# The mixer of a two-layer hybrid decoder: entered on splits of the un-normed rows, with weight columns stationary for the step sizes and the conv taps and SSD prologue in another order

## What was changed

**Entry.** `pre_norm(l, 1)` now writes gained, un-normed splits into HH, and DVE's `low_gained` into HL, inside `post_norm`; unit 0 of `w_in` runs by arrival on them, with the squares summed beside it, and unit 1 too. XN, XH and XL are made meanwhile, and units 2 to 7 use them. The results of units 0 and 1 (f of group 0) are multiplied by RINV on DVE (`first_projected`) into a new tile FS, from which ACT takes the sigmoids. The step sizes come behind unit 1 with the 16 weight columns stationary and XN moving (8 products of 320 columns), are copied to DTR and turned back by three small transposes ahead of unit 3.

**Turns and taps.** V's third turn comes behind the first scores; K's three turns have a bank each. The older taps of the first conv tiles run on DVE behind the head loop of group 1. ACT makes tap 3 of the other tiles before gate 0. Unit 7 of group 1's projections is split over places 14 and 15, the first half between the two rounds of selection matmuls. ACT loads the table of Ln and Exp before the last head's square.

**Mamba and output.** z units 2 and 3, the transposes of CS and the conv's Silus stand in another order; the squares are added on DVE first, so that four ones products are left of sixteen; Ln and Exp on ACT take the place of Sqrt and RECIPROCAL.

```diff
 HALVES = (((0, 0),), ((0, 1),), ((1, 0),), ((1, 1),), ((2, 0),), ((2, 1),), ((3, 0),), ((3, 1),), ((4, 0),), ((4, 1),), ((5, 0),), ((5, 1),),
-          ((6, 0),), ((6, 1),), ((7, 0), (7, 1)))
+          ((6, 0),), ((6, 1),), ((7, 0),), ((7, 1),))
...
-            for n, c in enumerate(CHUNKS[i]):
+            to, ready = (HH, ah_ready) if i == 1 else (XH, xh_ready)
+            for n, c in enumerate(ENTRY):
                 x_of(l, i, n)
-                if i != 1:
-                    for k in (2 * c, 2 * c + 1):
-                        q = copy(XH[:, k], X[:, k], gain(l, 2 * i, k))
-                    q.then_inc(xh_ready.sem, 1)
+                for k in (2 * c, 2 * c + 1):
+                    q = copy(to[:, k], X[:, k], gain(l, 2 * i, k))
+                q.then_inc(ready.sem, 1)
                 nc.scalar.activation(SQ[:, 2 * c:2 * c + 2], X[:, 2 * c:2 * c + 2], ACT.Square).then_inc(presq_ready.sem, 1)
             if i == 0 and l == 0:
                 split_hi(l, unit(1))
-            inverse_root(l, 2 * i + 1, RINV[:], PS[:, 0 if i == 1 else 7, 0:T])
+            inverse_root(l, 2 * i + 1, RINV[:], PS[:, 7, 0:T])
             if i == 1:
                 for c in range(4):
                     act.wait_ge(xn_ready.sem, xn_ready.after(l, 2 * c + 2))
...
+                if g == 0:
+                    if c == 0:
+                        return
+                    act.wait_ge(fs_ready.sem, fs_ready.after(l, 2))
+                    h, ps = slice(0, HG), FS[:]
                 nc.scalar.activation(pre[:, h], ps, ACT.Sigmoid).then_inc(fsig_ready.sem, 1)
                 nc.scalar.activation(kf[:, h], ps, ACT.Sigmoid, scale=-1.0).then_inc(fsig_ready.sem, 1)
...
+                newest_tap(l, 2)
             beside(13)
             act.wait_ge(ohg_ready.sem, ohg_ready.after(l, g * 4 + 4))
             if g == 1:
                 act.wait_ge(hs_stored[2].sem, hs_stored[2].after(l, 16))
             copy(HH[:, 4 * g:4 * g + 4, :], SQO[:]).then_inc(ohh_ready.sem, 1)
-            beside(14)
+            beside(15)
...
+            conv_silu(l, 0)
             gate(l, 1)
-            newest_tap(l, 1)
-            conv_silu(l, 0)
-            gate(l, 2)
-            act.wait_ge(xc_ready.sem, xc_ready.after(l, 2))
-            newest_tap(l, 2)
-            conv_silu(l, 1)
...
                 copy(CUMS[r, n], PS[r, 1, 64:112].rearrange("p (n h) -> p n h", h=MH)[:, n]).then_inc(cum_ready.sem, 1)
+            conv_silu(l, 1)
+            gate(l, 2)
+            act.wait_ge(xc_ready.sem, xc_ready.after(l, 4))
+            conv_silu(l, 2)
+            act.wait_ge(hs_stored[2].sem, hs_stored[2].after(l, 32))
+            act.wait_ge(csturn_ready.sem, csturn_ready.after(l, 1))
+            copy(CO[:].rearrange("p (b c) -> p b c", b=3), PS[0:27, 0:3, :]).then_inc(co_ready.sem, 1)
+            act.wait_ge(co_ready.sem, co_ready.after(l, 1))
+            act.dma_start(o["conv_prompt"][ds(l, 1), 0].rearrange("o j c -> (o j) c"), CO[0:3, :]).then_inc(co_stored.sem, 16)
+            act.dma_start(o["conv_sample"][ds(l, 1)].rearrange("o b j c -> (o b j) c"), CO[3:27, :]).then_inc(co_stored.sem, 16)
...
+            for g in range(2):
+                dve.wait_ge(sqs_ready.sem, sqs_ready.after(l, g + 1))
+                s = SQS[:, 4 * g:4 * g + 2]
+                V.tensor_tensor(s, s, SQS[:, 4 * g + 2:4 * g + 4], ALU.add).then_inc(sqssum_ready.sem, 1)
+            for g in range(2):
+                dve.wait_ge(sqssum_ready.sem, sqssum_ready.after(l, g + 1))
...
-            dve.wait_ge(sroot_ready.sem, sroot_ready.after(l, 2))
-            V.reciprocal(SQS[:, 0:2], SQS[:, 0:2]).then_inc(srinv_ready.sem, 1)
...
             for c in range(8):
+                if c == 1:
+                    first_projected(l)
                 split_lo(l, ahead(unit(U_IN + c)))
-                if c == 0:
+                if c == 2:
                     dt_first(l)
-                if c == 3:
+                if c == 4:
...
                 beside(9 + h)
-                if g == 1 and h < 3:
-                    older_tap(l, 0, h)
             if g == 0:
                 decays(l, 1)
+            else:
+                for j in range(3):
+                    older_tap(l, 0, j)
 
             dve.wait_ge(go_ready.sem, go_ready.after(l, g * 2 + 2))
             for j in range(2):
...
+            dve.wait_ge(dtp_ready.sem, dtp_ready.after(l, 1))
+            V.tensor_copy(DTR[:], PS[0:MH, 7, 0:T]).then_inc(dtr_ready.sem, 1)
+            for c in range(2):
+                V.tensor_tensor(FS[:, 2 * c:2 * c + 2], PS[:, 2 * c:2 * c + 2, 0:T],
+                                RINV[:].rearrange("p (o t) -> p o t", o=1).broadcast_to([P, 2, T]), ALU.mult).then_inc(fs_ready.sem, 1)
 
         def dt_first(l):
 
-            dve.wait_ge(dtp_ready.sem, dtp_ready.after(l, 1))
+            dve.wait_ge(dturn_ready.sem, dturn_ready.after(l, 1))
             for r, n in ROWS:
-                V.tensor_tensor(DTW[r, 0, n], PS[r, 7, 0:48].rearrange("p (n h) -> p n h", h=MH)[:, n],
+                V.tensor_tensor(DTW[r, 0, n], PS[r, 0, T:T + 48].rearrange("p (n h) -> p n h", h=MH)[:, n],
...
             scale(order[0])
-            if i == 0:
-                scale(order[1])
             add(0)
             for n in range(1, 4):
-                if i:
-                    scale(order[n])
-                    low(n - 1)
-                elif n < 3:
-                    scale(order[n + 1])
+                scale(order[n])
+                low(n - 1)
                 add(n)
             low(3)
...
             slot, n, _ = u
             pe.wait_ge(lo_ready.sem, lo_ready.after(l, n) + 1)
-            for n, c in enumerate(CHUNKS[i]):
-                if i != 1:
-                    pe.wait_ge(presq_ready.sem, presq_ready.after(l, 4 * i + n + 1))
-                    for k in (2 * c, 2 * c + 1):
-                        q = pe.matmul(PS[:, 7, 0:T], ONES[:], SQ[:, k], start=(n == 0 and k == 2 * c), stop=(n == 3 and k > 2 * c))
-                    if n == 3:
-                        q.then_inc(stat_ready.sem, 1)
-                pe.wait_ge(xl_ready.sem, xl_ready.after(l, 4 * i + n + 1))
+            hi, lo, ready, before = (HH, HL, al_ready, 0) if i == 1 else (XH, XL, xl_ready, 4 * i)
+            for n, c in enumerate(ENTRY):
+                pe.wait_ge(presq_ready.sem, presq_ready.after(l, 4 * i + n + 1))
+                for k in (2 * c, 2 * c + 1):
+                    q = pe.matmul(PS[:, 7, 0:T], ONES[:], SQ[:, k], start=(n == 0 and k == 2 * c), stop=(n == 3 and k > 2 * c))
+                if n == 3:
+                    q.then_inc(stat_ready.sem, 1)
+                pe.wait_ge(ready.sem, ready.after(l, before + n + 1))
                 for s, b in enumerate(banks):
                     for k in (2 * c, 2 * c + 1):
-                        q = dense(PS[:, b, 0:T], slot, k * 256 + s * P, XH[:, k], XL[:, k], n == 0 and k == 2 * c, n == 3 and k > 2 * c)
+                        q = dense(PS[:, b, 0:T], slot, k * 256 + s * P, hi[:, k], lo[:, k], n == 0 and k == 2 * c, n == 3 and k > 2 * c)
...
             for c in range(8):
+                if c == 2:
+                    pe.wait_ge(xl_ready.sem, xl_ready.after(l, 8))
                 if c == 3:
+                    pe.wait_ge(dtr_ready.sem, dtr_ready.after(l, 1))
+                    pe.wait_ge(fs_ready.sem, fs_ready.after(l, 1))
+                    for n, (t0, tn) in enumerate(TILES):
+                        q = pe.transpose(PS[0:tn, 0, T + n * MH:T + (n + 1) * MH], DTR[:, t0:t0 + tn], IDENT[0:MH, 0:MH])
+                    q.then_inc(dturn_ready.sem, 1)
+                if c == 4:
                     pe.wait_ge(dt_step.sem, dt_step.after(l, 2))
-                if c in (4, 5):
-                    pe.wait_ge(fsig_ready.sem, fsig_ready.after(l, 2 * (c - 3)))
+                    pe.wait_ge(fs_ready.sem, fs_ready.after(l, 2))
                 if c in (6, 7):
                     pe.wait_ge(q_ready.sem, q_ready.after(l, c - 5))
                 if c == 0:
                     by_arrival(l, unit(U_IN), (0, 1), 1)
+                elif c == 1:
...
+                if c == 1:
 
                     pe.wait_ge(wdt_in.sem, wdt_in.after(l, 16))
-                    for n, (t0, tn) in enumerate(TILES):
-                        for k in range(DT_):
-                            q = pe.matmul(PS[0:tn, 7, n * MH:(n + 1) * MH], XN[:, k, t0:t0 + tn], WDT[:, k],
-                                          start=(k == 0), stop=(k == DT_ - 1))
+                    pe.wait_ge(xn_ready.sem, xn_ready.after(l, 8))
+                    pe.wait_ge(rinv_ready.sem, rinv_ready.after(l, 3))
+                    for k in range(DT_):
+                        q = pe.matmul(PS[0:MH, 7, 0:T], WDT[:, k], XN[:, k], start=(k == 0), stop=(k == DT_ - 1))
                     q.then_inc(dtp_ready.sem, 1)
...
+            for j, n in enumerate(TURNS[:2]):
+                turn(PROJ[g][3][:], n, 4 + j, vturn_ready)
```

(22 more changed lines are left out.)

148 lines of the change are left out of this document (75 added, 73 removed).

## The computation

```python
def _mixer(xn, lb, s_hg, s_ssm, s_conv, w_in, conv_w, ...):
    u = xn @ w_in
    q, fr, iv, go, z, xbc, dt = jnp.split(u, PROJ_SPLITS, axis=-1)
    ...
    o_hg, s_hg_new = _gla_chunked(q, k, v, g_log, s_hg.astype(f32))
    ...
    xbc_c, s_conv_new = _causal_conv(xbc, s_conv, conv_w, conv_b)
    ...
    dt = jax.nn.softplus(dt.astype(f32) + dt_bias.astype(f32))
    ...
    y, s_ssm_new = _ssd_chunked(xs, dt, A, Bh, Ch, s_ssm.astype(f32))
    y = y + d_skip.astype(f32)[:, None] * xs
    y = y.reshape(Bsz, L, M_DINNER) * jax.nn.silu(z.astype(f32))
    ...
    o = jnp.concatenate([o_hg, y], axis=-1).astype(xn.dtype) @ w_out
```

## The kernel as it stood

| | |
|---|---|
| median of 3 runs | 1950.45 us (1948.14 to 1950.9) |
| the profiled execution | 1951.21 us, its span 1949.4 us |
| PE busy | 1814.7 us (93%) |
| DVE, ACT, POOL busy | 1020.9, 774.9, 245.6 us |
| chain that ended last | PE 86%, ACT 5%, DVE 4%, all others 1% or less |
| DMA | mean 128 GB/s |

### Profiler output for the unedited kernel

How to read it: one execution, slowest core, us unless ns; L and a number is a source line. 1 busy time by engine, 2 the same in 40 slices (tenths; PEclk the granted TensorE clock), 3 DMA queues, 4 the chain that set the end, 5 groups by cost and what they waited for, 6 DMA issues and landing times.

```text
span 1949.4 us, 28997 instructions
## 1 busy us (share of the span) xinstructions
PE 1814.7 (93%) x12352; PEld 1709.0 (88%) x12352; DVE 1020.9 (52%) x1179; ACT 774.9 (40%) x900; POOL 245.6 (13%) x147
## 2 busy tenths in 40 slices
PE   7999989899987999999999999899998889899998
PEld 6999979887875789999989999798787758899997
DVE  5454344656556555543354443456575666544433
ACT  5444235222235445443344433432312554444423
POOL 0111000031113200110001110000302041011100
PEclk9999989999988999999999999899998989999998
DMA  4444424433343443444434444252433433344442
GB/s 143 147 151 151 151 89 130 119 114 119 93 133 109 141 130 108 151 151 151 150 105 145 147 145 151 76 176 65 125 108 114 131 116 114 109 151 151 151 151 70
DMA packets 237467, 250.12 MB, mean 128 GB/s; under 512 B 6920, under 2 KB 221648, under 8 KB 237382
## 3 DMA queue, kind: packets, MB, share of 16 engines
q1 hardware_dynamic: 199264, 230.18, 37.3%
q10 hardware_dynamic: 38118, 18.72, 3.5%
HBM read 228.36 MB, written 20.52 MB: 128 GB/s over the span
## 4 chain that ended last, share of the span: by engine, by line
PE 86%; ACT 5%; DVE 4%; DMA 1%; issue 1%; POOL 1%; ACTq 0%; SPq 0%; DVEq 0%; POOLq 0%
PE PS L1481 25%; PE PS L1482 24%; PE PS L1483 24%; PE PS L1586 4%; ACT WH L638 2%; PE PS L1502 1%; PE PS L1705 1%; DMA ssm_sample<-SIN 1%; PE PS L1556 1%; PE PS L1823 1%; DVE MS L1141 1%; DVE ACC L1234 0%; PE PS L1786 0%; PE PS L1613 0%; PE PS L1694 0%
## 5 line engine op out<-in xcount | busy, mean ns | idle before, releaser
L1016 DVE TENSOR_TENSOR WL<-RAW,WH 128x2048 fp32r<-128x2048 f32 x200 | 471.6, 2358 | 532.7 <-ACT WH L638 532.6
L1481 PE MATMUL PS<-XH,WH 128*128 128x320 f32 x2240 | 713.4, 318 | 22.2 <-DVE XL L1111 7.8
L638 ACT ACTIVATE WH<-RAW 128x2048 fp32r<-128x2048 f32 x200 | 382.7, 1914 | 852.4 <-PE PS L1483 831.8
L1482 PE MATMUL PS<-XL,WH 128*128 128x320 f32 x2240 | 701.0, 313 | 0.0
L1483 PE MATMUL PS<-XH,WL 128*128 128x320 f32 x2240 | 700.9, 313 | 0.0
L1481 PEld LDWEIGHTS PS<-XH,WH 128*128 128x128 f32 x2240 | 429.8, 192 | 45.6 <-issue 19.2
L1482 PEld LDWEIGHTS PS<-XL,WH 128*128 128x128 f32 x2240 | 429.2, 192 | 1.7 <-issue 0.8
L1483 PEld LDWEIGHTS PS<-XH,WL 128*128 128x128 f32 x2240 | 428.6, 191 | 0.0
L1481 PE MATMUL PS<-HH,WH 128*128 (+1 forms) x960 | 297.4, 310 | 7.4 <-DVE HF L1175 3.9
L1483 PE MATMUL PS<-HH,WL 128*128 (+1 forms) x960 | 296.6, 309 | 0.0
L1482 PE MATMUL PS<-HL,WH 128*128 (+1 forms) x960 | 296.6, 309 | 0.0
(11 more groups left out here) (274 smaller groups left out, 1561.1 us busy)
## 6 DMA issues: line engine op xcount, KB each, us to landing
RAW<-w_in SPq DMA_DIRECT2D x52, 1024.0 KB, 5.3
RAW<-ffn_w_gate SPq DMA_DIRECT2D x44, 1024.0 KB, 5.3
RAW<-ffn_w_up SPq DMA_DIRECT2D x44, 1024.0 KB, 5.3
RAW<-ffn_w_down SPq DMA_DIRECT2D x44, 1024.0 KB, 4.9
RAW<-w_out SPq DMA_DIRECT2D x16, 1024.0 KB, 4.9
SIN<-state_ssm SPq DMA_DIRECT2D x16, 512.0 KB, 4.1
ssm_sample<-SIN SPq DMA_DIRECT2D x16, 512.0 KB, 4.1
SIN<-state_hgrn ACTq DMA_DIRECT2D x12, 512.0 KB, 4.4
```

The source lines that it names most:

```text
L638: return nc.scalar.activation(out, in_, ACT.Copy, scale=scale)
L1016: V.tensor_tensor(WL[:, slot, :], RAW[:, slot, :], WH[:, slot, :].bitcast(F32), ALU.subtract).then_inc(lo_ready.sem, 1)
L1481: pe.matmul(out, wh, hi, start=first, stop=False)
L1482: pe.matmul(out, wh, lo, start=False, stop=False)
```

## Forecast, written ahead of the run

PE, busy 93% of the span and 86% of the chain, was taken to bound the kernel, each stall costing idle time and half clock. Terms summed to 27.2 a layer, 54.4 in both, giving 1896 us; range 1876 to 1920.

## Measured

New time over old: 0.9683, so faster.

The changed kernel took 1887.92 us (median of 4 executions, 1885.63 to 1889.83) against 1949.89 for the kernel before: a ratio of 0.9683, with a 95% interval of 0.9668 to 0.9698. That is 62 us less, where 54 were forecast (1896). The profiled execution has a span of 1885.3 us against 1949.4. PE is busy for 1779.5 us (94%) against 1814.7, so of the 64 us between the spans 35 are PE work that went faster or is left out, and 29 are waits.

A forecast was written before the change was run, and what follows sets the result against it.

The forecast's parts named there:

- V's turns: V's third turn behind the first scores: the wait for VTOK and the half clock behind it go, +10.7 a layer.
- K's turns: A bank each for K's three turns: the third no longer waits, a shorter bank wait remains, +3.5 a layer (1.7 to 5.5).
- taps: Older taps out of group 1's head loop: YT products span 19.9 instead of 27.4, +7.5; taps ahead of GO, -0.3.
- Rival (a): Idle time goes, but half clock appears a little later over the same kind of work: about 1913, chance 0.15.
- Entry: Mixer's entry by arrival like SwiGLU's, +5.0 (4.5 to 5.6), and new step-size products, +1.7: 6.7 a layer.
- The step sizes: 320 columns moving instead of 16: the swap itself 0, the slow stretch behind the products should not come, +1.7 a layer.
- case (d): DVE's new work at the entry is late for unit 2, so the entry's 6.7 go twice: 1909, inside the range.
- Unit 7 between the selection rounds: PE waits 2.96 for GO at unit 7's first half, -1.2, with half clock behind it, -3.0 a layer.
- Prologue: Mamba's start: XC's transposes begin 1 to 1.7 earlier, POOL's chain to the first pair's L1823 no shorter; +1.0 a layer.
- Rival (c): Slower: the loop over 8 pairs loses its slack through late sample states; 1955 if each pair takes 3.7 longer, chance 0.03.
- Rival (b): The stall at GO brings no half clock and the prologue runs at full clock: +3.0 each a layer, 1884, chance 0.12.
- Output: Ones passes 8 instead of 32, Ln and Exp without a table load there: +2.3 a layer.

The follow-up runs named there:

- b_vturn: The kernel before with V's third turn alone moved behind the first scores: 1940.86 us, ratio 0.9927.
- b_vfill: The kernel before with PE's wait for VTOK filled by four fp32 products of 320 columns, third turn still ahead of the scores: 1942.31 us, ratio 0.9972.
- b_taps: The kernel before with the older taps of the first conv tiles alone moved behind group 1's head loop: 1937.74 us, ratio 0.9928.
- a_dt16: The changed kernel with the old 16-column step-size products, in the new place behind unit 1: 1890.73 us over five executions, two of them 1922.87 and 1929.03.
- c_14back: The changed kernel with BMK made early on POOL and both halves of unit 7 behind both selection rounds again: 1870.73 us, ratio 0.9599.
- c_gofill: The changed kernel with BMK made early on POOL and PE's wait for GO filled by eight fp32 products of 192 columns: 1875.62 us, ratio 0.9618.
- a_goswap: The changed kernel with ACT's Silu of GO (group 0) ahead of its split of a weight unit: 1880.21 us, ratio 0.9648.
- a_again: The changed kernel run once more, unchanged: 1886.69, 1888.07 and 1890.03 us, but also 1918.83 and 1920.61; ratio 0.9668 without these two.
- a_zswap: The changed kernel with z unit 3's Silu alone behind the unit, the next weight unit's splits moved into the first pair: 1912.44 us, median of six.
- c_fix: The changed kernel with BMK early on POOL, GO's Silu ahead of the split, and z unit 3's Silu ahead of its splits: 1909.77 us, ratio 0.9797.
- a_bmk: The changed kernel with POOL making the first pair's BMK ahead of WXB and CM: 1874.19 us, ratio 0.9602.

## Afterwards

### Why the prediction was right, and where its terms were off

The time lies in the range, and most terms came out within 0.3 us, as the table shows.

**V's turns, K's turns, taps.** Right in size and cause. b_vturn, b_vfill and b_taps show each local gain at its place, and that the V turn's 5.5 is about half idle time, half clock. Rival (a), half clock over the same kind of work, is refuted at V's place: the whole stage ran at full clock. It is not refuted in general, since of b_vturn's 22 only about 10 arrived, with half clock further on. K's turns were not undone alone. Beside b_vturn, which lacks their edit, the changed kernel's two K stages are 2.4 and 1.3 shorter, 3.7 a layer for the 3.5 forecast.

**Entry.** The sum is right (6.6 for 6.7), its two terms are not, and they cancel. The entry by arrival brought 5.75, outside its bounds of 4.5 to 5.6: the first unit was done after 16.90, like the faster of the two SwiGLU entries (17.08) and not like their mean. What parts those two is a slow stretch of 6.83 at the entry, which begins 0.3 behind the scaling in layer 0 and 2.7 in layer 1; in the result it begins at 0.6 and 0.9. In traces of the same entry where it begins at 2.5 or later, the way to the step sizes takes 0.9 more, and 4.8 of the gain are left.

The step sizes, with what stands behind them, brought 0.9 instead of 1.7: the slow stretch went, as a_dt16 shows, but unit 2 waits 0.27 for its low split and the three small turns take another 0.3. That wait is short, so case (d) did not come. The entry by arrival was not undone alone; for it the stage times speak.

**Unit 7 between the selection rounds.** The mechanism was right: the wait was 3.02 for the 2.96 forecast, and c_14back takes the 2.6 back. The half clock was over-sized: 3.0 assumed from V's place, 1.5 measured (14.01 with it, 12.48 without), because the slow stretch was 3.41 long and not 6.83. That it came at all in both layers is partly chance, as c_gofill's count shows. ACT's GO starts 0.02 behind the table load's end again, so the 1.38 of drain in the Trainium skill (ScalarE: Activation LUTs, "What ACT_TABLE_LOAD costs") does not show here either. a_goswap adds that even the 1.28 of the load is hidden when ACT comes to it idle.

**Prologue.** This step was mis-sized, 2.4 and 3.3 where 0.7 stood, and its parts were wrong with opposite signs. XC's transposes began 4.3 earlier, not 1 to 1.7. The waits and the move of the CS transposes (1.40) give 2.6 of it: 2.45 and 5.02 of waiting went, 0.63 and 2.88 came. The other 1.8 is clock. A half clock behind z unit 3's wait had been put at 1.7 and did not come; it could not have delayed the start of the transposes in any case, since it would lie behind that. And the kernel before had run slowly here, behind the selection products and over the running sums, where the changed one stays at full clock:

```profile
569.50:572.80 3.30, 3.30 (x12) 3.30 (x13) 3.30 (x5) 1.27 (x1) 0.00 (x0) 0.50 0.00 0
596.80:610.30 13.50, 7.38 (x33) 5.65 (x33) 5.54 (x10) 5.38 (x13) 2.57 (x3) 0.50 0.25 79
```

The second stretch also covers XC's transposes: ten of them took 2.40 in the earlier trace rows and take 1.28 now, so they are not bound less by the clock than dense work, as I had written. With them at full clock POOL's first WX starts 2.79 behind the first transpose instead of 3.83, and its second waits 0.19 instead of 0.99; besides, WXB takes 1.89 instead of 2.35. So the way to the first L1863, which I had called fixed by POOL, fell from 14.8 to 12.6. (Where half clock fell on this stretch, in layer 0 of a_again, it took 14.7 again.) Then the hole for BMK, named as "about 3.3", was 2.6, and lowered the clock over the whole first pair, 4.6.

**Rival (c).** The pair loop as the place where the kernel could lose was named with the wrong mechanism (late states from memory), and with too low a chance. The loop can stay at half clock: 4.6 us a pair, up to 31 us in a layer. Traces of a_dt16, a_zswap and c_fix show the loss, the times of a_again and a_goswap point to it, and c_fix has it in all executions. It did not reverse the sign, but the forecast had no term for it, and the 4 executions of the result happened to be free of it. That is luck: the long executions of the same kernel, 1919 and 1921, lie at the upper end of the range, 1920, and beyond it.

**Rival (b)**, 1884, had both new stalls without half clock; both brought it in the result. a_bmk shows what the second is worth, wait and half clock together: 13.7 less.

**Output.** 2.5 for 2.3: the ones passes take 1.25 instead of 4.54, with a wait of 1.80 for Ln and Exp behind them. Here too the result was spared: in 8 of the 20 layers traced of the changed kernel and its variants a slow stretch of 3.41 follows this wait, and the stage takes 50.3 instead of 48.75.

### What to carry to other kernels

Count a stall of PE twice: its idle time, and the half clock that may follow it, which filling the wait with idle products can show apart. Look hardest at the stall in front of a stretch of small matmuls, for there the clock may not come back while the stretch lasts: a wait of 2.6 us cost 4.6 a layer behind it in the result and 31 in one layer of a_dt16. A local gain elsewhere can be lost there, so compare stage by stage and run often enough to see the spread. And on the engine that empties PSUM, put what PE waits for ahead of the split and the table load.

### What the runs showed of the hardware that was not expected

A loop of small matmuls (128 x 128 and narrower, 5.60 us a pair at full clock, 10.18 at half) can keep a low clock for very long. Behind the first or second pair's start the slow stretch lasted 10.24 us in the result, 6.83 and 10.24 in a_again, 17.07 and 27.31 in b_vturn, 47.79 and 64.85 in c_fix, 75.09 and 58.03 in a_zswap and 81.92 in a_dt16. PE was busy without a gap over all of these but the last, which has one gap of 0.69. Layer 0 of a_zswap and layer 1 of c_fix:

```profile
583.80:658.80 75.00, 75.00 (x412) 47.52 (x412) 32.10 (x72) 22.39 (x75) 14.96 (x9) 0.50 0.38 112
1526.20:1590.90 64.70, 64.70 (x358) 41.02 (x357) 25.28 (x61) 19.43 (x66) 13.54 (x8) 0.50 0.40 117
```

Where dense work of 320 columns follows (V's and K's turns, GO, the output) the slow stretch was 3.41 or 6.83 us, and 10.24 twice, at V's turns in layer 1 of b_taps. The same loop, entered at full clock, kept it through all eight pairs in a_bmk. So PE's busy share in the trace does not tell which clock it will be granted, and what ends the slow stretch in the loop is not shown.

Nor does the length of a wait tell alone whether half clock follows. It did behind each of the eight waits of 2.3 to 2.5 at V's turns in the kernel before and b_taps, behind 4 of 8 of 2.29 at K's turns of group 0 (both layers of b_vturn and b_vfill, neither of the kernel before and b_taps), behind 8 of 12 of 3.02 at GO, and behind 8 of 20 of 1.80 at the output.
